# A streaming encoder trunk on eight cores: x loaded from two queues, norm sums over two pairs of chunks, a new order

**Profiler page.** How to read it: one execution, slowest core, us unless ns; L and a number is a source line. 1 busy time by engine, 2 the same in 40 slices (tenths; PEclk the granted TensorE clock), 3 DMA queues, 4 the chain that set the end, 5 groups by cost and what they waited for, 6 DMA issues and landing times.

```text
span 3413.2 us, 59445 instructions; the slowest of 8 cores (3400.1 to 3413.2 us)
## 1 busy us (share of the span) xinstructions
PE 3328.2 (98%) x20508; PEld 1866.4 (55%) x20508; DVE 2211.0 (65%) x4003; ACT 1345.9 (39%) x2388; POOL 319.0 (9%) x550
## 2 busy tenths in 40 slices
PE   7999999999999999999999999989999999999998
PEld 3555555555555565555555555544555555555554
DVE  3233665666766652383223998999899998998325
ACT  2111475656775641161112512543426325236113
POOL 0000000000000000000000000001111111111000
PEclk9999999999999999999999999999999999999999
DMA  8333467566445553443343555646675565555644
GB/s 188 58 61 60 85 123 137 102 108 118 81 85 102 97 93 71 75 86 59 64 75 62 100 90 92 119 70 120 117 128 105 89 115 97 102 100 104 120 75 99
DMA packets 96790, 326.88 MB, mean 96 GB/s; under 512 B 13936, under 2 KB 36976, under 8 KB 86256
## 3 DMA queue, kind: packets, MB, share of 16 engines
q0 software_dynamic: 78624, 302.45, 51.0%
q1 hardware_dynamic: 17872, 20.63, 2.0%
HBM read 580.92 MB, written 10.46 MB: 173 GB/s over the span
## 4 chain that ended last, share of the span: by engine, by line
PE 89%; DVE 4%; issue 3%; DMA 2%; ACT 2%; DVEq 0%; ACTq 0%; POOL 0%; SPq 0%; POOLq 0%
PE ps L477 86%; PE ps L700 2%; DMA WS<-win 1%; DMA GU<-wgu 1%; DVE xres L586 1%; DVE xres L584 1%; DVE xbf L605 0%; ACT arena L345 0%; ACT L345 0%; DMA xres<-x 0%; DVE arena L884 0%; PE ps L787 0%; PE ps L754 0%; DVE xres L638 0%; DVE HB L622 0%
## 5 line engine op out<-in xcount | busy, mean ns | idle before, releaser
L477 PE MATMUL ps<-xbf,GU 128*128 128x392 bf16 (+2 forms) x10240 | 1853.2, 340 | 36.0 <-ACT xbf L345 16.3
L477 PEld LDWEIGHTS ps<-xbf,GU 128*128 128x128 bf16 x10240 | 998.6, 98 | 829.8 <-issue 52.5
L477 PE MATMUL ps<-HB,DN 128*128 128x392 bf16 (+2 forms) x5120 | 929.7, 339 | 7.1 <-DVE HB L622 6.7
L345 ACT ACTIVATE SG<-ps 128x448 f32<-128x448 f32 (+2 forms) x640 | 327.9, 516 | 1424.2 <-PE ps L477 1318.3
L622 DVE TENSOR_TENSOR HB<-SG,ps 128x448 bf16<-128x448 f32 (+2 forms) x640 | 373.1, 585 | 641.6 <-PE ps L477 605.2
L477 PEld LDWEIGHTS ps<-HB,DN 128*128 128x128 bf16 x5120 | 497.6, 98 | 403.4 <-issue 14.4
L884 DVE SCALAR_TENSOR_TENSOR arena<-arena,vecs_sb 128x384 f32<-128x384 f32 (+1 forms) x1200 | 700.3, 639 | 7.3 <-DVE arena L884 0.5
L638 DVE SCALAR_TENSOR_TENSOR xres<-ps,xres 128x392 f32<-128x392 f32 (+2 forms) x560 | 329.7, 589 | 304.3 <-PE ps L477 299.5
L477 PE MATMUL ps<-xbf,WS 128*128 128x384 bf16 (+4 forms) x2304 | 370.3, 311 | 10.2 <-DMA WS<-win 4.5
L490 POOL DMA_DIRECT2D GU<-wgu x256 | 137.5, 537 | 2208.9 <-PE ps L477 2045.6
L477 PEld LDWEIGHTS ps<-xbf,WS 128*128 128x128 bf16 x2304 | 189.8, 98 | 160.8 <-issue 17.7
(11 more groups left out here) (98 smaller groups left out, 1496.2 us busy)
## 6 DMA issues: line engine op xcount, KB each, us to landing
GU<-wgu POOLq DMA_DIRECT2D x256, 512.0 KB, 6.5
DN<-wdn POOLq DMA_DIRECT2D x128, 512.0 KB, 9.1
WS<-win POOLq DMA_DIRECT2D x40, 1024.0 KB, 10.0
WS<-wp POOLq DMA_DIRECT2D x30, 1024.0 KB, 9.3
WS<-wout POOLq DMA_DIRECT2D x10, 1024.0 KB, 8.6
xres<-arena POOLq DMA_DIRECT2D x32, 224.0 KB, 3.1
xres<-arena POOLq DMA_DIRECT2D x32, 196.0 KB, 3.0
xres<-x SPq DMA_DIRECT2D x4, 896.0 KB, 20.3
```

Source lines behind the costliest of these rows:

```text
L345: return lambda e: e.activation(out(), in_(), func, **kw)
L477: ins = e.matmul(out(), l(), r(), start=(first and i == 0), stop=(last and i == npair - 1))
```

**Timings so far.**

| | us |
|---|---|
| median of the runs | 3417.2 |
| the profiled execution's own time | 3414.75 |
| its span (slowest core; the cores lie between 3400.1 and 3413.2) | 3413.2 |
| TensorE busy | 3328.2 (98%) |
| VectorE busy | 2211.0 (65%) |
| ScalarE busy | 1345.9 (39%) |
| TensorE busy in the first 30 us | 9.34 |
| TensorE busy in 30 to 600 us | 560.71 |
| TensorE busy in 2200 to 2600 us (VectorE 373.48) | 386.63 |
| TensorE busy in the last 33 us | 17.25 |

**Reference program.**

```python
def trunk(x, hgrn_state, conv_cache, w):          # D_MODEL 1024, D_FF 4096, DEPTH 2
    for i in range(DEPTH):
        x = layer_norm(ALPHA * x + 0.5 * swiglu(x, gate[i, 0], up[i, 0], down[i, 0]), g[i, 0], b[i, 0])
        m = hgrn2_mixer(...) if i % 2 == 0 else conv_mixer(...)
        x = layer_norm(ALPHA * x + m, g[i, 1], b[i, 1])
        x = layer_norm(ALPHA * x + 0.5 * swiglu(x, gate[i, 1], up[i, 1], down[i, 1]), g[i, 2], b[i, 2])

def swiglu(x, w_gate, w_up, w_down):
    return (jax.nn.silu(x @ w_gate) * (x @ w_up)) @ w_down

def layer_norm(x, g, b):
    mu = jnp.mean(x, -1, keepdims=True)
    var = jnp.mean(jnp.square(x - mu), -1, keepdims=True)
    return (x - mu) * lax.rsqrt(var + LN_EPS) * g + b
```

**Change tried.** The first two x tiles come from two queues, the halves with chunks 4 to 7 from ScalarE's; the second weight block isn't held back any more, and the third waits for the first x tile, not the second. Modes p and q add pairs (chunks 0, 1) + (2, 3) in one operation of double width, and (4, 5) + (6, 7) in another, with float32 squares of double width. The modes of the norms are set anew; block 0's second pass of part B is recorded behind the arena's change. A pool of hidden buffers has 9408 columns instead of 9728, a matmul route for convolution taps that no tile used is gone, and some 40 penalties have new values.

```diff
-LNM = {"F1A": "pqxe", "F1B": "p", "HA": "pxe", "F2A": "pqxe", "HB": "pqxe", "F3A": "px", "F2B": "pqxe", "LA": "p", "CA": "pxe", "F3B": "dx", "LB": "e", "CB": "pxe", "F4A": "pqx", "F4B": "pqe"}
-NH = 19
+LNM = {"F1A": "pqxe", "F1B": "p", "HA": "pqxe", "F2A": "pqxe", "HB": "pqxe", "F3A": "px", "F2B": "px", "LA": "px", "CA": "pxe", "F3B": "dxe", "LB": "xe", "CB": "pqxe", "F4A": "pqx", "F4B": "pqe"}
+HCOLS = 9408
...
-        ZQ = [sb(f"ZQ{i}", [128, 2, 512], BF16) for i in range(2)]
+        ZQ = [sb(f"ZQ{i}", [128, 2, WZ], F32) for i in range(2)]
...
-                sp_dma(f"ix{i}_{c0}", lambda e, c0=c0: e.dma_start(...), wr=..., byt=2048.0 * n, after=after)
+                sp_dma(f"ix{i}_{c0}", lambda e, c0=c0: e.dma_start(...), wr=..., byt=2048.0 * n, after=after, eng="act" if i < 2 and c0 else "sp")
...
             for c0 in range(0, 8, 2):
                 zap, zr = zs(c0)
                 zq = Buf(P_zq)
+                half = c0 % 4 == 2
                 if "p" in mode:
-                    V(lambda e, c0=c0, zap=zap: e.tensor_tensor(zb[:, c0, t0:t0 + n], zap()[:, 0, :], zap()[:, 1, :], ALU.add), rd=zr + [nest], wr=zb_r(t0, n, [c0]), n=n, pen=0.200, after=allw)
...
+                    if half:
+                        V(lambda e, c0=c0, a=prev[0], zap=zap: e.tensor_tensor(two(c0 - 2), a(), zap(), ALU.add), rd=prev[1] + zr + [nest], wr=zb_r(t0, n, range(c0 - 2, c0)), n=2 * n, pen=0.200, after=allw)
+                        row(b1, c0 - 2, 0 if c0 == 2 else 6)
...
                 if "q" in mode:
-                    zq2 = Buf(P_zq)
-                    sq = []
-                    for x, z in ((0, zq), (1, zq2)):
-                        sq.append(A(lambda z=z: zf(z), lambda zap=zap, x=x: zap()[:, x, :], AF.Square, rd=zr + [nest], wr=[z], n=n, pen=0.250, after=allw + lsq))
...
+                    sq = A(lambda zq=zq: zf(zq), lambda zap=zap: zap(), AF.Square, rd=zr + [nest], wr=[zq], n=2 * n, pen=0.300, after=allw + ([] if sq is None else [sq]))
+                    if half:
+                        V(lambda e, c0=c0, zp=prev[2], zq=zq: e.tensor_tensor(two(c0), zf(zp), zf(zq), ALU.add), rd=[prev[2], zq, nest], wr=zb_r(t0, n, range(c0, c0 + 2)), n=2 * n, pen=0.200)
+                        row(b2, c0, 0 if c0 == 2 else 6)
...
-                    gus.append(load(P_gu, w_gu[l, s, j], ..., rd=[RX0[j - 1]] if first and j in (1, 2) else ()))
+                    gus.append(load(P_gu, w_gu[l, s, j], ..., rd=[RX0[0]] if first and j == 2 else ()))
...
         ffn_pass(1, 0, FT_A, GR_A, 3, modes=LNM["F3A"])
-        ffn_pass(0, 1, FT_B, GR_B, 2, modes=LNM["F2B"])
         V(lambda e: e.tensor_scalar(e3[:, 0:8], vecs[:, BGO:BGO + 8], 0.5, None, ALU.mult), [Rvec], [Re3, Rhl], 8)
         V(lambda e: e.memset(fz[:, 0:1], 0.0), [], [Rar], 1)
         V(lambda e: e.memset(halo[:], 0.0), [Rar], RH, 240)
         sp_dma("icc", ...)
+        ffn_pass(0, 1, FT_B, GR_B, 2, modes=LNM["F2B"], via=V2B)
```

More of the change, by code:

```diff
@@ L39 @@
 WA, WB = max(n for _, n in FT_A), max(n for _, n in FT_B)
+WZ = max(n for _, n in FT + HT + CT)
 assert all(sum(n for _, n in x) == TB for x in (HT_A, CT_A)) and all(sum(n for _, n in x) == T for x in (FT, HT, CT))
@@ L249, in schedule @@
         ready = {e: [] for e in ENGS}
-        dma_free = {"sp": 0.0, "pool": 0.0}
+        dma_free = {"sp": 0.0, "pool": 0.0, "act": 0.0}
         aset = None
@@ L381, in build_nc @@
         DN = [sb(f"DN{i}", [128, 2, 1024], BF16) for i in range(4)]
-        HB = sb("HB", [128, NH * 512], BF16)
-        SG = sb("SG", [128, 2, 512], F32)
-        ZQ = [sb(f"ZQ{i}", [128, 2, 512], BF16) for i in range(2)]
-        VR = [sb(f"VR{i}", [128, 512], F32) for i in range(1)]
+        HB = sb("HB", [128, HCOLS], BF16)
+        SG = sb("SG", [128, 2, WZ], F32)
+        ZQ = [sb(f"ZQ{i}", [128, 2, WZ], F32) for i in range(2)]
+        VR = [sb(f"VR{i}", [128, WZ], F32) for i in range(1)]
         vecs = sb("vecs_sb", [128, NV], F32)
@@ L397, in build_nc @@
         WS = [sb(f"WS{i}", [128, 4096], BF16) for i in range(2)]
-        DG = [sb(f"DG{i}", [128, 2, 128], F32) for i in range(3)]
         ARENA_F = 10464
@@ L439, in build_nc @@
         P_dn = Pool("dn", DN)
-        P_hB = Pool("hb", [HB[:, WB * i:WB * (i + 1)] for i in range(NH * 512 // WB)])
-        P_hA = Pool("ha", [HB[:, WA * i:WA * (i + 1)] for i in range(NH * 512 // WA)])
+        P_hB = Pool("hb", [HB[:, WB * i:WB * (i + 1)] for i in range(HCOLS // WB)])
+        P_hA = Pool("ha", [HB[:, WA * i:WA * (i + 1)] for i in range(HCOLS // WA)])
         Rh = R("hspace")
@@ L492, in load, with sp_dma @@
             return b
-        def sp_dma(semkey, fn, rd=(), wr=(), byt=0, after=()):
-            rec("sp", 0.2, fn, rd=rd, wr=wr, sem=semkey, byt=byt, after=after)
+        def sp_dma(semkey, fn, rd=(), wr=(), byt=0, after=(), eng="sp"):
+            rec(eng, 0.2 if eng == "sp" else 0.6, fn, rd=rd, wr=wr, sem=semkey, byt=byt, after=after)
         RX0 = {0: R("x0"), 1: R("x1")}
@@ L501, in load_x @@
             for c0 in (0, 4):
-                sp_dma(f"ix{i}_{c0}", lambda e, c0=c0: e.dma_start(out=xres[:, c0:c0 + 4, t0:t0 + n], in_=xin[i][:, c0:c0 + 4]), wr=xr_r(t0, n, range(c0, c0 + 4)) + ([RX0[i]] if i in RX0 and c0 == 4 else []), byt=2048.0 * n, after=after)
+                sp_dma(f"ix{i}_{c0}", lambda e, c0=c0: e.dma_start(out=xres[:, c0:c0 + 4, t0:t0 + n], in_=xin[i][:, c0:c0 + 4]), wr=xr_r(t0, n, range(c0, c0 + 4)) + ([RX0[i]] if i in RX0 and c0 == 4 else []), byt=2048.0 * n, after=after, eng="act" if i < 2 and c0 else "sp")
         def cast_x(i):
@@ L550, in ln_stats @@
             allw = allw + list(hold_to)
+            flat = lambda z: z.v[:].rearrange("p a b -> p (a b)")
+            zf = lambda z: flat(z)[:, :2 * n].rearrange("p (a b) -> p a b", b=n)
+            zh = lambda z: flat(z).bitcast(BF16)[:, :2 * n].rearrange("p (a b) -> p a b", b=n)
+            two = lambda c0: zb[:, c0:c0 + 2, t0:t0 + n]
+            row = lambda b, c0, c1: mm(lambda: b.v[:, :n], [(lambda: ones[:], lambda c=c: zb[:, c, t0:t0 + n]) for c in (c0, c0 + 1)], b,
+                                       zb_r(t0, n, range(c0, c0 + 2)) + [Rones, nest], n, first=c1 == 0, last=c1 == 6)
+            prev = sq = None
             for c0 in range(0, 8, 2):
@@ L569, in ln_stats @@
[L569 to L576, removed]
+                    if half:
+                        V(lambda e, c0=c0, a=prev[0], zap=zap: e.tensor_tensor(two(c0 - 2), a(), zap(), ALU.add), rd=prev[1] + zr + [nest], wr=zb_r(t0, n, range(c0 - 2, c0)), n=2 * n, pen=0.200, after=allw)
+                        row(b1, c0 - 2, 0 if c0 == 2 else 6)
+                else:
+                    if "d" in mode:
+                        V(lambda e, c0=c0, zap=zap: e.tensor_copy(two(c0), zap()), rd=zr + [nest], wr=zb_r(t0, n, range(c0, c0 + 2)), n=2 * n, k=2, pen=0.000, after=allw)
+                    else:
+                        A(lambda c0=c0: two(c0), zap, AF.Copy, rd=zr + [nest], wr=zb_r(t0, n, range(c0, c0 + 2)), n=2 * n, pen=0.200, after=allw)
+                    row(b1, c0, c0)
@@ new lines, in ln_stats @@
+                if "q" in mode:
+                    sq = A(lambda zq=zq: zf(zq), lambda zap=zap: zap(), AF.Square, rd=zr + [nest], wr=[zq], n=2 * n, pen=0.300, after=allw + ([] if sq is None else [sq]))
+                    if half:
+                        V(lambda e, c0=c0, zp=prev[2], zq=zq: e.tensor_tensor(two(c0), zf(zp), zf(zq), ALU.add), rd=[prev[2], zq, nest], wr=zb_r(t0, n, range(c0, c0 + 2)), n=2 * n, pen=0.200)
+                        row(b2, c0, 0 if c0 == 2 else 6)
+                else:
+                    A(lambda zq=zq: zh(zq), lambda zap=zap: zap(), AF.Square, rd=zr + [nest], wr=[zq], n=2 * n, pen=0.300, after=allw)
+                    mm(lambda: b2.v[:, :n], [(lambda: ones[:], lambda c=c, zq=zq: zh(zq)[:, c, :]) for c in (0, 1)], b2,
@@ L597, in res_ln @@
                     if "x" in mode and c % 2 == 0:
-                        V(lambda e, zc=zc, g_=g_, b_=b_: e.tensor_scalar(zc(), zc(), vc(g_), vc(b_), ALU.mult, ALU.add), rd=[Rvec], wr=rc, n=n, k=2, pen=0.850)
+                        V(lambda e, zc=zc, g_=g_, b_=b_: e.tensor_scalar(zc(), zc(), vc(g_), vc(b_), ALU.mult, ALU.add), rd=[Rvec], wr=rc, n=n, k=2, pen=0.800)
                     else:
-                        A(zc, zc, AF.Identity, rd=[Rvec], wr=rc, n=n, bias=vc(b_), scale=vc(g_), pen=0.500)
+                        A(zc, zc, AF.Identity, rd=[Rvec], wr=rc, n=n, bias=vc(b_), scale=vc(g_), pen=1.050)
                     if c % 2 == 1:
@@ L648, in ffn_pass @@
                 for j in range(j0, j0 + nj):
-                    gus.append(load(P_gu, w_gu[l, s, j], 1048576, lambda v: v[:].rearrange("p a k c -> p (a k c)"), rd=[RX0[j - 1]] if first and j in (1, 2) else ()))
+                    gus.append(load(P_gu, w_gu[l, s, j], 1048576, lambda v: v[:].rearrange("p a k c -> p (a k c)"), rd=[RX0[0]] if first and j == 2 else ()))
                     if first and j == 0:
@@ L710, in head @@
```

(24 more changed lines are left out.)

88 lines of the change are left out of this document (32 added, 56 removed).

**After the run.** Change in run time: -0.24%.

The kernel after takes 3412.7 us (median of the runs) against 3417.3 us of the kernel before beside it; the ratio is 0.9976, with a 95% interval of 0.9968 to 0.9985. That is 8 us, or 0.24%: measurably faster, and the forecast of 3410 us was close. The profiled execution took 3403.61 us.

The account below looks back on a forecast made before the run. The prediction took TensorE to bound the kernel, busy for 3328.2 of 3413.2 us. Its sum was 3417 − 4 (start) − 2 (matrix work) − 2 (join) + 1 (tail) = 3410 us, range 3398 to 3420.

Parts of the forecast that it names:

- The start: First matmuls: halves from two queues and a weight load let go at once shorten TensorE's 4.64 and 1.41 us waits; −4 us.
- Matrix work: Norm-sum matmuls: first mixer's norms lose 16, last mixer's lose 8, block 0's second pass gains 8; net −2 us.
- The join behind the second pass and the convolution: Waits of 5.8, 3.8 and 2.6 us there: new order and mode may take 2 us or move them elsewhere.
- The tail: Last norm's add on the final chain covers two pairs, about 1 us instead of 564 ns; +1 us.
- The danger: Strongest opposing case: late ScalarE casts, and new order opening some 10 us waits in the mixers; about 3428 us.
- The other half of that danger: At the start: ScalarE blocks while issuing its transfers, so its casts of the first x tile come late; no separate size.

**Why the prediction was nearly right, for other reasons than it gave.**

**The main cause.** The kernel became 8 us (0.24%) faster because TensorE stands idle less where the mixers end, and because it has 2.0 us less matrix work. On the four cores with complete records its idle time over the span fell from 80.1 to 75.5 us and its busy time by 2.3. The idle time (medians of eight cores) fell where part A's first mixer ends, from 8.9 to 5.0 us in 908 to 1057 us, of which 1.4 were given back where part B's ends, and at the last mixer's end, from 3.1 to 1.0 in 3087 to 3380 us.

**Why the waits shrank is argued in part.** In the changed kernel 16 gate/up and 64 down matmuls of part B's first pass are left as cover when part A's last out-projection of the first mixer begins; in the kernel before, none. Two runs fit this: with that pass let forward by a penalty of 0.05 us the idle time there rose from 4.5 to 26.6 us and the time by 32 us on core 1; with the changed kernel's norm code under the old penalties it is 26.7, and 14.4 when that pass is held back, for 13.1 us less. One does not: the kernel before with the same hold has more left than the changed kernel, and its idle time rose from 8.6 to 15.8 us, its time to 1.0045. And with none left the idle time is 8.6 us in the kernel before, 12.5 with the new penalties alone and 26.7 with the norm code under the old ones. So left-over work does not set the wait by itself. What ScalarE does between the steps of the norm bears on it: in the run with the pass let forward the longest wait, 16.3 us, ended with a mixer step that stood on ScalarE behind part B's norm. No run changed that order alone.

**What carries the gain.** Neither part of the change alone. The norm code and its modes alone made the kernel slower, 1.0096; the new penalties alone, 1.0077; the change with the old penalties, 1.0099; together, 0.9976. The likely reading, which no run tests, is that the modes and the penalties were fitted to each other: a list scheduler turns each small change into another order, and the order either covers a mixer's end or leaves it bare.

**The start, forecast at −4 us, brought nothing.** The prediction reasoned that the bytes don't come faster and only their order improves, and that the two waits of 4.64 and 1.41 us would go. They went, but the first matmul came 3.5 us later (median of eight). The likely reason is that the second weight block, let go at once, and the second queue's halves take their share of DMA engines that are all busy: in 10 to 20 us of core 2 their share is 1.01 and 0.98. No run parted the two.

```profile
10.00:15.00 5.00, 0.00 (x0) 0.00 (x0) 0.58 (x1) 1.41 (x2) 0.00 (x0) 1.00 1.01 207
15.00:20.00 5.00, 0.55 (x2) 0.29 (x3) 1.55 (x4) 1.73 (x3) 1.11 (x1) 1.00 0.98 262
```

ScalarE casts the second half of the first tile at 18.44 us on that core, at 14.47 before:

```profile
18.44 0.87 ACT L344 ACTIVATE xbf<-xres 128x800 bf16<-128x800 f32 x1 [2.70 <-DMA xres<-x]
```

The Trainium skill, "DMA: Bandwidth & Descriptors", section "Issuing engines are not separate DMA queues", says that transfers started by different engines run on the same 16 DMA engines and interleave, so that a second issuer saves only the sequencer's time; this trace agrees, with the shares of 1.01 and 0.98 and a first tile that was cast 4 us later, not sooner, for coming from two queues. The step that failed is the end of the sum: the prediction took the removed waits as gain, without looking where both orders meet again. They meet at the wait for the fourth weight block, after 144 matmuls in either kernel: TensorE restarts at 52.16 us after and at 52.77 before, and with the loads of before put back in the changed kernel the ratio is 0.9973 instead of 0.9976.

**Matrix work, forecast at −2 us, held.** Weight loads count 396 matmuls with the matrix of ones instead of 412, as forecast: 16 fewer at the first mixer's norms and 8 fewer at the last mixer's, 8 more in block 0's second pass. By their columns (4736 in all, at 2.4 GHz) this is 2.0 us, and TensorE's busy time fell by 2.3 us on the cores with complete records. No run took these matmuls away alone.

**The join behind the second pass and the convolution, forecast at −2 us, gave nothing.** The longest wait changed its name, 5.8 us behind VectorE before and 6.6 behind ScalarE after, and TensorE's idle time from the last down matmul of block 0 to the first of block 1 (part B) stayed, 11.2 and 11.3 us. The profiled execution lost some 2 us there, but to a granted clock of 0.81 on all cores; with the loads of before put back, and no lowered clock there, the same order took 66.7 us against 66.1 before, with 8 norm matmuls of 448 columns, about 1.5 us, added to block 0's second pass. The prediction let a wait shrink because an order is new; a new order gives no such reason, and it named none.

**The tail, forecast at +1 us, was right.** The chain that ended last on core 3 has two adds of about 1 us where it had one of 0.64:

```profile
3381.49 1.05 DVE xbf L558
3382.59 1.10 DVE xbf L569
```

From the last residual add (3387.61 before, 3380.78 here) to the end of that core (3403.7 and 3398.3) it is 16.1 us before and 17.5 after.

**What the prediction missed.** Its sum held −4 us for the start and −2 for the join, which both came out near nothing; the mixers' ends, which it put only among the dangers ("opens waits of some 10 us in the mixers"), gave about 4 us of idle time. The total came out within 3 us because the errors cancelled, and that is luck. The danger was real: with the norm code under the old penalties waits of 8.8 and 7.7 us opened at the first mixer's end, and each half of the change alone was 0.8 to 1% slower. The other half of that danger did not come: ScalarE's two issues took 1.09 us from 1.05 us on (core 1), and the wait before its first cast ended with the landing of x, at 12.62 us.

**What to carry to other kernels.**

Where two streams of work cover each other, look at the end of each stage that TensorE can't fill by itself: count the matmuls of the other stream that are left there, and follow what ScalarE and VectorE do between the steps that TensorE waits for. A stream that runs ahead is used up when it is needed, but holding it back is no remedy by itself: in the kernel before it raised the idle time from 8.6 to 15.8 us. Read a start to the point where the old and the new order meet again before any removed wait is counted. A change of many tuned numbers in a list-scheduled kernel is one piece: its halves can be slower than either end, so a gain can't be split among them.

**What the runs showed of the hardware that was not expected.**

Behind a long wait the matmuls that follow were slow as well, which adds to the price of an uncovered mixer's end. In the run with part B's first pass let forward TensorE did nothing from 940 to 950 us, and its granted clock was 0.65 in that stretch, 0.50 (1.2 GHz) in the next ten microseconds and 0.83 in the ten after, with 40 matmuls in them. The Trainium skill, "TensorE: Matmul & The Clock Gate", Part 1, says that the throttled state is the default and that activity releases it; this trace agrees, with 0.50 behind the wait.

A granted clock between the two levels held on some cores of a die and not on others. In the run with the old penalties and the hold, core 2 and core 1 from 60 to 120 us, both busy all the time:

```profile
60.00:120.00 60.00, 60.00 (x298) 32.18 (x297) 14.78 (x26) 5.50 (x11) 2.64 (x5) 0.81 0.27 45
```

```profile
60.00:120.00 60.00, 60.00 (x361) 35.14 (x360) 18.18 (x32) 6.50 (x13) 3.69 (x7) 1.00 0.35 62
```

298 matmuls against 361 is 0.83, near the ratio of the clocks. The order of the program did not bring it on: the run with the pass let forward has the changed kernel's order up to 409 us, and in the same stretch cores 2, 3, 6 and 7 had 0.81 in it and no core had in the changed kernel. There all eight cores had 0.81 at 2271 us, for 5 to 15 us. What brought it on is open; no run was made for it.
